# The first norm's weight vector: one row, spread over the partitions by two products with a row of ones

## The edit

The weights of the first norm are loaded as one row (4 KB) into partition 0 of `gain0`. GpSimd sets a row of 128 ones in a buffer that isn't used at that time. After 4 of the warm-up products TensorE waits for both and makes two products of the row of ones (one partition, 128 columns) with the halves of the weight row (one partition, 512 columns), which leave the weights in all 128 partitions of two PSUM banks. Eight warm-up products follow, so there are 12 in place of 16. VectorE waits for both products and reads the weights of this norm from PSUM. The other norms are as before.

```diff
@@ block.sync @@
                 if t == 0:
-                    sp.dma_start(gain[0], norm_mix_g[0:1, :].to_broadcast([P, D])).then_inc(g0_loaded, 16)
+                    sp.dma_start(gain0[0:1, :], norm_mix_g[0:1, :]).then_inc(g0_loaded, 16)
@@ block.gpsimd @@
             pool.memset(eps_c[:, :], EPS).then_inc(eps_set, 1)
+            pool.memset(hT_lo_first[0:1, 0:P], 1.0).then_inc(ones_set, 1)
             pool.memset(ident[:, :], 0.0).then_inc(masks_set, 1)
@@ block.vector, norm(m) @@
                     if m == 0:
-                        dve.wait_ge(g0_loaded, 16)
+                        dve.wait_ge(g0_spread, 2)
...
                         dve.scalar_tensor_tensor(out=hn[:, t, cols], in0=h[:, t, cols], scalar=stat[:, 2, k:k + 1],
-                                                 in1=gain[m % 2][:, cols], op0=ALU.mult,
+                                                 in1=gain[m % 2][:, cols] if m else pY[q][:, :], op0=ALU.mult,
                                                  op1=ALU.mult).then_inc(hn_ready, 1)
@@ block.tensor @@
             pe.wait_ge(masks_ready, 1)
-            keep_clock(pU, 16)
+            keep_clock(pU, 4)
+            pe.wait_ge(ones_set, 1)
+            pe.wait_ge(g0_loaded, 16)
+            for q in range(2):
+                pe.matmul(pY[q][:, :], hT_lo_first[0:1, 0:P], gain0[0:1, q * BANK:(q + 1) * BANK],
+                          start=True, stop=True).then_inc(g0_spread, 1)
+            keep_clock(pU, 8)
             mix(0)
```

More of the change, by code:

```diff
@@ L125, in hybrid_encoder @@
         sg_t = sb("sg", [P, BANK])
-        sb("hT_lo_first", [P, BANK])
+        hT_lo_first = sb("hT_lo_first", [P, BANK])
         hmul_t = sb("hmul", [P, BANK])
@@ L206, in hybrid_encoder @@
                                                         sem("row_loaded"), sem("rw_loaded"))
-        g0_loaded = sem("g0_loaded")
+        g0_loaded, ones_set, g0_spread = sem("g0_loaded"), sem("ones_set"), sem("g0_spread")
         g_loaded = [sem(f"g_loaded{i}") for i in range(2)]
```

## The program it belongs to

```python
def rmsnorm(x, g):
    x32 = x.astype(jnp.float32)
    y = x32 * lax.rsqrt(jnp.mean(x32 * x32, axis=-1, keepdims=True) + EPS)
    return (y * g.astype(jnp.float32)).astype(x.dtype)

def reference(x, norm_mix_g, w_in, ...):          # x (1, 256, 1024), norm_mix_g (2, 1024)
    h = x
    for i in range(DEPTH):                        # 2
        hn = rmsnorm(h, norm_mix_g[i])
        h = h + hybrid_mixer(hn, w_in[i], ...)
        hn = rmsnorm(h, norm_ffn_g[i])
        ...                                       # dense SwiGLU, then 8 experts, top 2
    return rmsnorm(h, norm_final_g)
```

## Baseline

| | |
|---|---|
| time, median of 3 runs | 1348.54 us (1348.48 to 1350.3) |
| profiled execution, its own time | 1347.84 us |
| its span | 1346.0 us |
| TensorE (PE) busy | 1329.5 us, 99% |
| VectorE (DVE) busy | 1073.6 us, 80% |
| ScalarE (ACT) busy | 893.7 us, 66% |
| share of PE in the chain that ended last | 97% |
| moved by DMA | 442.71 MB, mean 329 GB/s |

### One profiled run, no edit

How to read it: one execution, slowest core, us unless ns; L and a number is a source line. 1 busy time by engine, 2 the same in 40 slices (tenths; PEclk the granted TensorE clock), 3 DMA queues, 4 the chain that set the end, 5 groups by cost and what they waited for, 6 DMA issues and landing times.

```text
span 1346.0 us, 18227 instructions
## 1 busy us (share of the span) xinstructions
PE 1329.5 (99%) x6834; PEld 1133.7 (84%) x6834; DVE 1073.6 (80%) x768; ACT 893.7 (66%) x678; POOL 25.2 (2%) x36
## 2 busy tenths in 40 slices
PE   8999999999999999999999999999999999999996
PEld 7989999988888888888888888888888888888885
DVE  5575444465779888888988888898988889898997
ACT  6354333354467778778777877877787777777774
POOL 1100000000010000000000000000000000000020
PEclk9999999999999999999999999999999999999998
DMA  9958777542989999999999999999999999999960
GB/s 334 317 183 261 247 247 248 185 148 87 349 338 409 393 370 393 383 379 369 410 359 376 393 382 377 368 410 377 360 390 385 373 371 411 375 361 384 370 254 34
DMA packets 160279, 442.71 MB, mean 329 GB/s; under 512 B 7520, under 2 KB 52832, under 8 KB 160240
## 3 DMA queue, kind: packets, MB, share of 16 engines
q1 hardware_dynamic: 158224, 435.84, 87.3%
q0 software_dynamic: 2016, 6.34, 1.3%
HBM read 424.85 MB, written 17.30 MB: 328 GB/s over the span
## 4 chain that ended last, share of the span: by engine, by line
PE 97%; DVE 1%; DMA 1%; issue 1%; ACT 0%; SPq 0%; ACTq 0%; DVEq 0%
PE pS L1207 10%; PE pS L1208 10%; PE pS L1209 10%; PE pY L1207 8%; PE pY L1209 8%; PE pY L1208 8%; PE pU L1207 6%; PE pU L1208 6%; PE pU L1209 6%; PE pG L1209 6%; PE pG L1207 6%; PE pG L1208 6%; PE pS L1479 2%; DMA raw<-in_w_in_dram 1%; DVE hn L796 1%
## 5 line engine op out<-in xcount | busy, mean ns | idle before, releaser
L776 DVE TENSOR_TENSOR w_lo<-raw,w_hi 128x2048 fp32r<-128x2048 f32 x201 | 459.4, 2290 | 137.6 <-ACT w_hi L544 136.9
L544 ACT ACTIVATE w_hi<-raw 128x2048 fp32r<-128x2048 f32 x201 | 385.3, 1917 | 186.8 <-PE pS L1209 72.2
L776 DVE TENSOR_TENSOR w_lo<-late,w_hi 128x2048 fp32r<-128x2048 f32 x144 | 330.1, 2292 | 53.2 <-ACT w_hi L544 52.2
L544 ACT ACTIVATE w_hi<-late 128x2048 fp32r<-128x2048 f32 x144 | 276.3, 1919 | 88.5 <-PE pY L1209 44.2
L1207 PE MATMUL pS<-w_hi,xT_hi 128*128 128x512 f32 x444 | 173.0, 390 | 0.0
L1209 PE MATMUL pS<-w_hi,xT_lo 128*128 128x512 f32 x444 | 172.8, 389 | 0.0
L1208 PE MATMUL pS<-w_lo,xT_hi 128*128 128x512 f32 x444 | 172.7, 389 | 0.0
L1207 PE MATMUL pY<-w_hi,hT_hi 128*128 128x512 f32 x384 | 150.3, 391 | 0.0
L1209 PE MATMUL pY<-w_hi,hT_lo 128*128 128x512 f32 x384 | 149.6, 390 | 0.0
L1208 PE MATMUL pY<-w_lo,hT_hi 128*128 128x512 f32 x384 | 149.4, 389 | 0.0
L776 DVE TENSOR_TENSOR w_lo<-late_mix,w_hi 128x2048 fp32r<-128x2048 f32 x48 | 110.0, 2292 | 12.8 <-ACT w_hi L544 11.8
(11 more groups left out here) (288 smaller groups left out, 2079.4 us busy)
## 6 DMA issues: line engine op xcount, KB each, us to landing
raw<-in_moe_w_gate_dram SPq DMA_DIRECT2D x64, 1024.0 KB, 7.2
late<-in_moe_w_up_dram SPq DMA_DIRECT2D x64, 1024.0 KB, 7.3
raw<-in_moe_w_down_dram SPq DMA_DIRECT2D x56, 1024.0 KB, 7.9
late<-in_moe_w_gate_dram SPq DMA_DIRECT2D x40, 1024.0 KB, 6.8
late<-in_moe_w_down_dram SPq DMA_DIRECT2D x40, 1024.0 KB, 7.2
raw<-in_moe_w_up_dram SPq DMA_DIRECT2D x24, 1024.0 KB, 7.4
late_mix<-in_moe_w_up_dram SPq DMA_DIRECT2D x24, 1024.0 KB, 7.5
raw<-in_w_in_dram SPq DMA_DIRECT2D x16, 1024.0 KB, 7.1
```

The lines of the kernel that those rows point to most:

```text
L544: act.activation(slot_hi(n), slot_raw(n), ACT.Copy).then_inc(hi_ready, 1)
L776: dve.tensor_tensor(slot_lo(n), slot_raw(n), slot_hi(n).bitcast(F32), ALU.subtract).then_inc(lo_ready, 1)
```

## Measured

The kernel needs nearly the same time, 0.14% more.

| | before | after |
|---|---|---|
| time, median of 21 runs | 1347.87 us (1347.1 to 1350.3) | 1350.37 us (1349.55 to 1351.39) |
| profiled execution, its own time | 1347.84 us | 1350.08 us |
| its span | 1346.0 us | 1348.2 us |
| TensorE busy | 1329.5 us | 1332.2 us |
| first transposes start | 7.80 us | 11.18 us |

The ratio of the times is 1.0014, with a 95% interval of 1.0007 to 1.0020: the kernel became 1.9 us slower (0.9 to 2.7 us). The two medians lie 2.50 us apart, which is inside that interval. The last two lines of the table say where: the first product with weights starts 1.97 us later, and what follows it takes as long as before, within 0.3 us.

The account below looks back on a forecast made before the run. The prediction took TensorE, 99% busy, to bound the kernel. Earlier slot landing, mostly unused, against spread and warm-up products delaying the transposes summed to -0.3 to +1.6 us, most likely about +0.5 us: 1349.0 us, range 1346.8 to 1351.0 us.

Parts of the forecast that it names:

- A shift of the start goes to the end one for one: Whole kernel, TensorE 99% busy: a change in the start only shifts the first real products, microsecond for microsecond.
- The lighter load brings the slot forward by 1.3 to 1.5 us, to about 9.4 us: First 1 MB weight slot: half a megabyte less ahead of it, landing near 9.4 us in place of 10.8 us.
- The row itself: Load of the first norm's weight row at the start: lands when the first tile of x does, near 4.2 us.
- The gain is mostly unused, since the split stands behind the copies: ScalarE's split of the first slot: follows the transposed tile's copies, starting at 10.5 to 12.4 us, not 10.83 us.
- About 1.5 us for each spread product, both done near 7.3 us: Two added float32 TensorE products of 512 columns: slower than the late 0.86 us each; norm starts about 0.5 us later.
- 1.7 to 3.2 us for the eight warm-up products, transposes at 9 to 10.5 us: TensorE behind the spread products: eight warm-up products delay the transposes, which before began at 7.80 us.

## Looking back

### Why the prediction was right, and where it was short

The prediction said 1349.0 us, about 0.5 us above the kernel before, in a range of 1346.8 to 1351.0 us, with 84% for a difference within 0.2%. Measured were 1350.37 us and a ratio of 1.0014 (1.0007 to 1.0020): slower by 1.9 us, still within 0.2%, inside the range, and on the forecast side, but about four times the forecast step. The 1.9 us (and the 1.97 us by which the first product with weights came later) are also above the sum of its terms, which gave -0.3 to +1.6 us, though the interval of the 1.9 us, 0.9 to 2.7 us, reaches into it. So the mechanism was right, and that the time still lies in the range is owed to the margin around the sum and not to the sizes of the terms.

**The main cause.** TensorE itself now holds up the start. Ahead of the first transposes stand two spread products, 3.75 us, and eight more warm-up products, 3.52 us, all but the last few at TensorE's slow pace (128-column pieces of 421 ns, in place of 272 to 275 ns at the fast pace). The transposes start at 11.18 us in place of 7.80 us. The first of them had their input near 8.8 us. The kernel before had 1.4 us of slack there, since it then waited for its first weight slot, which landed at 10.80 us (2.19 + 8.61 us in its chain of waits); the rest, 1.97 us, is the delay of the first product with weights (12.88 to 14.85 us), and it reaches the end whole. With the eight warm-up products behind the spread taken out, the first product came at 13.42 us in the profiled execution, one of the faster ones, and the ratio was 1.0002 (0.9993 to 1.0011). With the old load, no spread and only more warm-up products (31 in place of 16), transposes at 10.08 us put the first product at 13.74 us, 3.66 us behind them as in the changed kernel (3.67 us). The places in the traces carry this; the times of these two kernels alone are too close to that before to show it. What stands clear by the times too is the light load with no spread and the weights left out: 0.9987 (0.9978 to 0.9996) against 1.0014 (1.0007 to 1.0020).

**A shift of the start goes to the end one for one** (right). In the kernels before and after, and in six others that changed the start in other ways, the span behind the first product with weights was 1332.9 to 1333.7 us.

**The lighter load brings the slot forward by 1.3 to 1.5 us, to about 9.4 us** (right as far as it is seen). With the light load alone and no spread the split started at 9.41 us, straight behind the copies, so the slot had landed by then, at least 1.39 us earlier; the first product came at 11.46 us, and the ratio was 0.9987 (0.9978 to 0.9996). The forecast left out that the slot alone would not have done it: before, ScalarE's copies ended only at 10.46 us, because the second tile of x came at 8.02 us. The lighter load brought that tile forward too, to 6.19 us. The row itself was taken up at 4.15 us; 4.2 us had been said.

**The gain is mostly unused, since the split stands behind the copies** (right, and more so: none of it is used). The split in the changed kernel started at 12.79 us with no wait for a transfer; said were 10.5 to 12.4 us.

**About 1.5 us for each spread product, both done near 7.3 us** (too small). They took 1.88 us each, 3.75 us in all, and ended at 7.9 us. The forecast had 0.86 us for such a product late in the kernel and took less than twice that, from pieces of 421 against 275 ns. But pieces overlap, and their lengths don't add up: products of 512 columns took 1.88 us against 0.86 us, 2.2 times. Both came wholly at the slow pace. With twelve warm-up products ahead of them the same two took 1.98 us in all.

**1.7 to 3.2 us for the eight warm-up products, transposes at 9 to 10.5 us** (the step that failed). They took 3.52 us, and the transposes started at 11.18 us. The upper end, 3.2 us, was eight times 0.40 us, the mean of the 16 warm-up products of the kernel before. That mean mixes two paces: their pace rose near 6.6 us, within the stretch. In the changed kernel it rose only near 10.7 us, so that nearly all eight were slow; the first four of its start took 2.08 us, 0.52 us each. The middle of what was said for the transposes was 9.75 us, and they came 1.4 us behind it: 0.5 us since the eight began at 7.82 us and not at 7.3 us, and 0.9 us since 3.36 us passed from there to the transposes in place of 2.45 us. The sum is short by the same 1.4 us (1.9 against 0.5 us).

The Trainium skill, in "TensorE: Matmul & The Clock Gate", Part 1, says that the slow half-rate clock is TensorE's default and that activity releases it. By that rule the first products of a start run slow whatever they are, and the trace agrees: before the change a microsecond has 6 or 7 pieces of warm-up from 2.6 to 6.6 us and 10 behind that, and after the change it has 7 from 8.6 to 10.6 us and 12 from 11.6 us on. The granted clock reads 1.00 in all these stretches, so it is the pace of the pieces that agrees, and the level of the clock there isn't shown.

**What stays open.** Why the pace rose late. With six warm-up products ahead of the spread in place of four TensorE had no pause, and most of its transposes still ran at 421 ns a piece. With products of 128 partitions in the spread's place, the rise came near 9.6 us, about 1 us sooner than after the change, but the products themselves cost the same 3.75 us. So the pause alone isn't the reason, and the single partition may be a part of it; neither is shown to be the whole. Each of these readings rests on one traced execution, and the rise can differ by about 2 us between kernels that begin alike.

### What to carry to other kernels

Replacing a replicated load by products moves work onto TensorE, and at the very start TensorE is the dearest place: a product there costs twice what the same product costs later in the trace (1.88 us against 0.86 us here). Warm-up products are free only while TensorE would otherwise wait: count them against the moment at which their successor's input is ready, and leave none behind that moment (near 8.8 us against 11.18 us here). And look at what stands in order on the engine that takes up the earlier data: with the lighter load alone the slot was there at least 1.4 us earlier, but ScalarE's order has the squares of the second tile and the copies of the transposed blocks ahead of it, and a late TensorE holds those copies back.

### What the runs showed of the hardware

TensorE's rise to the fast pace isn't at a fixed time. The kernel before and the one with 31 warm-up products begin alike, and yet differ in the warm-up's pieces in one microsecond (stretch, its length, PE busy and pieces, granted clock, DMA share, GB/s). From 4.6 to 5.6 us they are 6 in the kernel before:

```profile
4.60:5.60 1.00, 1.00 (x6) 1.00 0.84 225
...
6.60:7.60 1.00, 1.00 (x10) 1.00 1.00 397
```

and 10 in the other, which is about 2 us ahead:

```profile
4.60:5.60 1.00, 1.00 (x10) 1.00 0.95 250
```

That is as large as the whole loss. Whether it is a part of the 3 us between the fastest and the slowest run of the kernel before (1347.1 to 1350.3 us) isn't shown: only one of these runs has a trace.

The granted clock in the trace doesn't tell the two paces apart here: it reads 1.00 in all of these stretches. In the first 16 us of the eight kernels it read 0.50 (1.2 GHz) only in one, behind the spread that had twelve warm-up products ahead of it, with transposes of 421 ns a piece. The length of the pieces is the surer sign.

Two float32 products of 512 columns cost the same with one partition as with 128: 3.75 us each time at the slow pace. So do the weight loads at that pace (count, duration ns min/median/max, first and last start), here for one partition:

```profile
L1557 PEld LDWEIGHTS pY<-gain,hT_lo_first x4: 283/328/333, 4.1 to 6.0; 1*128 1x128 f32 x4
```

and for 128 partitions, in the warm-up of the kernel before:

```profile
L1228 PEld LDWEIGHTS pU<-ident x32: 192/333/333, 1.6 to 7.6; 128*128 128x128 f32 x32
```

The Trainium skill says of the load, in "TensorE: Matmul & The Clock Gate", Part 2, that its time goes by its columns, and that a load of 32 rows takes as long as one of 128. The trace agrees: the medians are 328 and 333 ns.
